# The SSD branch's output product moved into the mLSTM's forward part, one tile a step; an output stage of two groups

**Profiler page.** One profiled execution on the slowest core, in us unless ns is written; L12 is line 12 of the kernel. 1 busy time (PEld: TensorE's weight loads), 2 busy tenths in 40 slices (PEclk: granted clock), 3 DMA queues, 4 the chain that ended last, 5 costly groups with the idle time before them and its releaser, 6 DMA issues. The chain is left out here.

```text
span 991.9 us, 14499 instructions; the slowest of 8 cores (980.2 to 991.9 us)
## 1 busy us (share of the span) xinstructions
PE 865.7 (87%) x5579; PEld 765.7 (77%) x5579; DVE 539.7 (54%) x921; ACT 443.9 (45%) x906; POOL 153.9 (16%) x134
## 2 busy tenths in 40 slices
PE   3599999997998999899779786688599698999997
PEld 1269999986996878788678785578489687889885
DVE  2444448667131020144466543468666748999997
ACT  4334342222112121133745433277594457767774
POOL 0401000000000000240120002032136411111110
PEclk9799999998999999999889897899889898999999
DMA  8832435546349122279426848843166425666670
GB/s 256 287 127 93 141 124 173 166 119 226 119 152 254 43 74 97 91 207 203 145 48 146 206 119 231 187 112 97 43 193 196 138 75 189 217 232 233 214 253 27
DMA packets 85092, 155.05 MB, mean 156 GB/s; under 512 B 6784, under 2 KB 53776, under 8 KB 84768
## 3 DMA queue, kind: packets, MB, share of 16 engines
q1 hardware_dynamic: 81120, 138.49, 47.7%
q0 software_dynamic: 3904, 15.63, 4.1%
HBM read 137.32 MB, written 16.77 MB: 155 GB/s over the span
## 5 line engine op out<-in xcount | busy, mean ns | idle before, releaser
L266 PE MATMUL acc_mx<-uh,wh 128*128 128x274 f32 x288 | 92.3, 320 | 19.0 <-ACT wh L245 9.7
L250 DVE TENSOR_TENSOR wl<-raw,wh 128x1024 fp32r<-128x1024 f32 x36 | 51.8, 1438 | 78.3 <-ACT wh L245 77.2
L266 PE MATMUL acc_mx<-ul,wh 128*128 128x274 f32 x288 | 86.6, 301 | 0.0
L266 PE MATMUL acc_mx<-uh,wl 128*128 128x274 f32 x288 | 86.5, 300 | 0.0
L374 PE MATMUL acc<-uh,wh 128*128 128x402 f32 (+2 forms) x328 | 80.0, 347 | 1.1 <-issue 1.1
L374 PE MATMUL acc<-ul,wh 128*128 128x402 f32 (+2 forms) x328 | 78.5, 342 | 0.0
L374 PE MATMUL acc<-uh,wl 128*128 128x402 f32 (+2 forms) x328 | 78.2, 341 | 0.0
L266 PEld LDWEIGHTS acc_mx<-uh,wh 128*128 128x128 f32 x288 | 57.7, 200 | 23.1 <-issue 12.0
L1012 ACT ACTIVATE wh<-raw 128x1024 fp32r<-128x1024 f32 x22 | 23.3, 1060 | 111.7 <-DMA raw<-in_w_in_ch 91.6
L2809 PE MATMUL acc_o<-a_hi,wh_o 128*128 128x274 f32 x192 | 59.6, 310 | 14.1 <-DVE a_lo L2835 10.9
L374 PEld LDWEIGHTS acc<-uh,wh 128*128 128x128 f32 x328 | 59.4, 190 | 14.6 <-issue 14.6
(11 more groups left out here) (438 smaller groups left out, 2171.1 us busy)
## 6 DMA issues: line engine op xcount, KB each, us to landing
raw<-in_w_in_ch SPq DMA_DIRECT2D x53, 512.0 KB, 7.5
raw_u<-in_w_up SPq DMA_DIRECT2D x44, 512.0 KB, 5.0
raw<-in_w_ada SPq DMA_DIRECT2D x38, 512.0 KB, 6.7
raw<-in_w_o SPq DMA_DIRECT2D x24, 512.0 KB, 4.4
raw_d<-in_w_down SPq DMA_DIRECT2D x22, 512.0 KB, 5.8
ul_room<-scr_lines SPq DMA_DIRECT2D x24, 256.0 KB, 8.4
scr_xbc<-branch POOLq DMA_DIRECT2D x10, 576.0 KB, 8.9
slab<-scr_xbc SPq DMA_DIRECT2D x9, 640.0 KB, 9.2
```

What stands on the lines that cost most here:

```text
L250: dve.tensor_tensor(mx["wl"][:, n % MIX_RING, :, :], mx["raw"][:, n % RING, :, :], mx["wh"][:, n % MIX_RING, :, :].bitcast(F32), ALU.subtr ...
L266: m = pe.matmul(mx["acc"][:, n % 2, 0:M], w, mx[x][:, kt, cols], start=(kt == 0 and j == 0), stop=(kt == KD - 1 and j == 2))
```

**Old kernel.**

| | before |
|---|---|
| median of 3 runs | 995.21 us (990.77 to 999.86) |
| the profiled execution's own time | 993.95 us |
| its span on the slowest core | 991.9 us |
| spans of the eight cores | 980.2 to 991.9 us |
| mean granted PE clock of the cores | 0.941 to 0.951 |
| busy share of PE, DVE, ACT, POOL | 87%, 54%, 45%, 16% |

**Computes.**

```python
y = y_f + _flip(y_b) + lp['ssd_d'][:, None] * xs
y = rmsnorm(y.reshape(b, l, SSD_D_INNER) * jax.nn.silu(z), lp['ssd_norm'])
y_ssd = y @ lp['w_o_ssd']
...
h_f, C_f, n_f, m_f = mlstm_chunked(q, k, v, ...)
h_b, C_b, n_b, m_b = mlstm_chunked(_flip(q), _flip(k), _flip(v), ...)
hm = rmsnorm(h_f + _flip(h_b), lp['ml_norm'].reshape(ML_HEADS, ML_DV))
hm = hm.reshape(b, l, ML_V_WIDTH) * jax.nn.sigmoid(o)
y_ml = hm @ lp['w_o_ml']
g_ssd, g_ml = _split(gates, (D_MODEL, D_MODEL))
out = (jax.nn.sigmoid(g_ssd) * y_ssd + jax.nn.sigmoid(g_ml) * y_ml) @ lp['w_out']
...
h = h + gate1 * mix
u = rmsnorm(h, lp['norm_ffn']) * (1.0 + scale2) + shift2
```

**Modification.**

- The SSD branch's eight output tiles become tiles `MT` to `MB - 1` of the same interleaved row as the input projection's. The gate's tiles are made in steps 0 to 7 (before: 1, 3, ..., 15), step 8 splits the SSD operand into the place of the projection's input, and steps 9 to 16 make one output tile each. DVE multiplies each by the inverse root (`rstd_y`), whose squares are summed in steps 1 to 4, and writes it over the SSD branch.
- The mLSTM's gate is opened (sigmoid) at the end of the forward part.
- `out_proj` has two groups of eight. POOL multiplies the SSD product by its gate and adds it to the first group's result. In the first group DVE now has the merge, the shifts and the split of each tile; `w_out`'s first three tiles are accumulated together, one k-slice after another.
- Rings: four weight slots in `out_proj` in place of three; the low parts are shared out 10 to DVE and 6 to POOL (before 12 and 12).

```diff
-ML_STEPS = (1, 3, 5, 7, 9, 11, 13, 15)
+ML_STEPS = (0, 1, 2, 3, 4, 5, 6, 7)
+
+SPLIT_STEP, OUT_STEPS = 8, (9, 10, 11, 12, 13, 14, 15, 16)
...
     for kt in range(4 * half, 4 * half + 4):
+        if n == MT:
+            pe.wait_ge(mx["b_lo"], kt + 1)
...
         def tile_at(w):
+            if w in OUT_STEPS:
+                return MT + OUT_STEPS.index(w)
...
+                if w in SQUARE_STEPS:
+                    for q in squares_of(w):
+                        pe.wait_ge(sq_ready, q + 1)
+                        pe.matmul(ss_y, const(k, "ones"), sq_y[:, q % 2, :], start=(q == 0), stop=(q == KD - 1),
+                                  skip_group_check=True).then_inc(sq_done, 1)
...
-                if w == U + 4:
+                if w == SPLIT_STEP:
                     mix_out(act, mx, MT - 1)
+                    for q in range(KD):
+                        act.activation(mx["uh"][:, q, MIX_COLS], branch[:, 0, q, :], ACT.Copy, scale=col(k, "ssd_norm", q)
+                                       ).then_inc(mx["b_hi"], 1)
...
+            act.wait_ge(mx["out"], MT)
+            act.activation(mx["gate"][:, :, :], mx["gate"][:, :, :], ACT.Sigmoid)
...
+            def branch_out(n):
+
+
+                dve.wait_ge(mx["done"], n + 1)
+                dve.wait_ge(mx["out"], n)
+                dve.wait_ge(rstdy_ready, 1)
+                dve.tensor_tensor(branch[:, 0, n - MT, :], mx["acc"][:, n % 2, 0:M], rstd_y, ALU.mult
+                                  ).then_inc(mx["out"], 1)
...
-                if tile_at(w) is not None and tile_at(w) + 1 < MT:
-                    mix_low(dve, mx, tile_at(w) + 1)
+                tile = tile_at(w)
+                if tile is not None and tile + 1 < MB:
+                    mix_low(dve, mx, tile + 1)
+                if w == SPLIT_STEP:
+                    for q in range(KD):
+                        dve.wait_ge(mx["b_hi"], q + 1)
+                        dve.scalar_tensor_tensor(out=mx["ul"][:, q, MIX_COLS], in0=branch[:, 0, q, :],
+                                                 scalar=col(k, "ssd_norm", q),
+                                                 in1=mx["uh"][:, q, MIX_COLS].bitcast(F32), op0=ALU.mult,
+                                                 op1=ALU.subtract).then_inc(mx["b_lo"], 1)
+                if tile is not None and tile > MT:
+                    branch_out(tile - 1)
...
-        NT3, WS = 3 * KD, 3
+        NT3, WS, JOINT = 2 * KD, 4, 3
...
+            pool.wait_ge(gate_open, 1)
+            for q in range(KD):
+                pool.tensor_tensor(gate_ssd[:, q, :], gate_ssd[:, q, :], branch[:, 0, q, :], ALU.mult).then_inc(gated, 1)
+            low(pool, POOL_LOWS[0])
             for i in range(NT3):
...
+                if i < KD:
+                    pool.wait_ge(gated, KD)
+                    pool.wait_ge(out_done, i + 1)
+                    y = merged[:, i, 0:SEL], merged[:, i, SEL + GRID_W:SEL + GRID_W + WIN]
                     for dst, t in zip(y, (slice(0, SEL), slice(SEL, M))):
-                        m = pool.tensor_tensor(dst, dst, tm[:, q % 2, t], ALU.add)
+                        m = pool.tensor_tensor(dst, dst, gate_ssd[:, i, t], ALU.add)
                     m.then_inc(merged_ready, 1)
...
             weight(0)
             operand(0)
-            weight(1)
-            act.activation(gate_ml[:, :, :], gate_ml[:, :, :], ACT.Sigmoid).then_inc(gate_open, 1)
             act.wait_ge(gate_s_in, 16)
             act.activation(gate_ssd[:, :, :], gate_ssd[:, :, :], ACT.Sigmoid).then_inc(gate_open, 1)
+            weight(1)
+            weight(2)
...
+            for kt in range(KD):
+                for i in range(KD, KD + JOINT):
+                    if kt == 0:
+                        weights_ready(i)
+                    if i == KD:
+                        pe.wait_ge(a_lo, KD + kt + 1)
+                    products(i, kt)
...
-                elif gi == 1:
-                    dve.wait_ge(gate_ready, q + 1)
                     if q >= 2:
-                        dve.wait_ge(merged_ready, q - 1)
-                    link(dve.tensor_tensor(tm[:, q % 2, :], y, gate_ssd[:, q, :], ALU.mult))
-                    dve.sem_inc(tm_ready, 1)
-                    dve.sem_inc(out_done, 1)
-                    if q >= 2:
-                        operand_step(2, q - 2)
+                        operand_step(1, q - 2)
                     if q:
                         moved(q - 1)
```

More of the change, by code:

```diff
@@ L100 @@
 MZ, MQ, MO, MS, MG, MT = 0, 8, 12, 20, 28, 36
+MB = MT + KD
 SCAN_COLS = ((0, 0, W1), (1, O0, OUTER // 2), (2, O0 + OUTER // 2, OUTER // 2))
@@ L169, in build @@
               "wh": wh, "wl": wl, "uh": uh, "ul": ul, "room": room}
-        for n in ("w_hi", "w_lo", "done", "out"):
+        for n in ("w_hi", "w_lo", "done", "out", "b_hi", "b_lo"):
             mx[n] = nc.alloc_semaphore(f"mx_{n}")
@@ L228, in flat_stripe @@
     return stripe(mx, n).rearrange("p a b -> p (a b)")
+MIX_COLS = slice(S0, S0 + M)
 def mix_load(sp, a, mx, n):
@@ L236, in mix_load @@
         sp.wait_ge(mx["w_lo"], n - RING + 1)
[L237 removed]
+    src = a["w_in_ch"][NT + n] if n < MT else a["w_o"][KD + n - MT] if n < MB else a["w_o"][n - MB]
     sp.dma_start(mx["raw"][:, n % RING, :, :], src).then_inc(mx["raw_in"][n % RING], 16)
@@ L261, in mix_product @@
             pe.wait_ge(mx["out"], n - 1)
-    cols = slice(S0, S0 + M)
     for kt in range(4 * half, 4 * half + 4):
+        if n == MT:
+            pe.wait_ge(mx["b_lo"], kt + 1)
         wh, wl = mx["wh"][:, n % MIX_RING, kt, :], mx["wl"][:, n % MIX_RING, kt, :]
         for j, (w, x) in enumerate(((wh, "uh"), (wh, "ul"), (wl, "uh"))):
-            m = pe.matmul(mx["acc"][:, n % 2, 0:M], w, mx[x][:, kt, cols], start=(kt == 0 and j == 0),
+            m = pe.matmul(mx["acc"][:, n % 2, 0:M], w, mx[x][:, kt, MIX_COLS], start=(kt == 0 and j == 0),
                           stop=(kt == KD - 1 and j == 2))
@@ L2276, in mlstm_forward @@
         qw = slab[:, at:at + 2 * D].rearrange("p (d h i t) -> p d h i t", d=2, h=2, i=4)
+        at += 2 * D
+        rstd_y = slab[:, at:at + M]
+        sq_y = mx["ob"]
         sc = ctx.enter_context(nc.psum_tensor("sc_m", [P, 2, 4, C], F32))
@@ L2280, in mlstm_forward @@
         num = ctx.enter_context(nc.psum_tensor("num", [P, 2, 512], F32))
+        ss_y = last[:, 0:M]
         (s2_ready, exp_done, sc_done, wm_done, qw_done, num_done, h_copied, vw_ready,
@@ L2287, in mlstm_forward @@
         qm_ready, = open_sems(nc, "qm_ready")
-        gated, pick_done, em_sel, snap_ready, clamped = open_sems(
-            nc, *["m_" + n for n in ("gated", "pick_done", "em_sel", "snap_ready", "clamped")])
+        gated, pick_done, em_sel, snap_ready, clamped, sq_ready, sq_done, log_y, rstdy_ready = open_sems(
+            nc, *["m_" + n for n in ("gated", "pick_done", "em_sel", "snap_ready", "clamped", "sq_y", "sq_y_done", "log_y",
+                                     "rstd_y")])
         block = ctx.enter_context(nc.Block(no_gpsimd_drain=True))
@@ L2302, in mlstm_forward, with squares_of @@
         misc_at = {name: n for n, name in enumerate(uses)}
+        SQUARE_STEPS = (1, 2, 3, 4)
+        def squares_of(w):
+            return (2 * (w - 1), 2 * (w - 1) + 1)
         def turned(c, j):
@@ L2441, in _ @@
                             shared((name, cc))
+                        else:
+                            pe.wait_ge(log_y, 1)
                         for i in range(4):
@@ L2480, in _ @@
                 tile = tile_at(w)
-                if tile is not None and tile + 1 < MT:
+                if tile is not None and tile + 1 < MB:
                     mix_high(act, mx, tile + 1)
+                if w in SQUARE_STEPS:
+                    for q in squares_of(w):
+                        if q < 2:
+                            j = MG - MS + MO - MQ - MIX_OUT + q
+                            act.wait_ge(mx["stored"][j % MIX_OUT], mix_stored(j))
+                        else:
+                            act.wait_ge(sq_done, q - 1)
+                        act.activation(sq_y[:, q % 2, :], branch[:, 0, q, :], ACT.Square).then_inc(sq_ready, 1)
                 if r == 2 and c + 1 < NC:
@@ L2503, in _ @@
                     m.then_inc(misc_used, 1)
-                if tile is not None:
+                if tile is not None and tile < MT:
                     mix_out(act, mx, tile - 1)
-                if w == U + 4:
+                if w == SPLIT_STEP:
                     mix_out(act, mx, MT - 1)
+                    for q in range(KD):
+                        act.activation(mx["uh"][:, q, MIX_COLS], branch[:, 0, q, :], ACT.Copy, scale=col(k, "ssd_norm", q)
+                                       ).then_inc(mx["b_hi"], 1)
                 if r == 3 and 1 <= c <= NC:
@@ L2513, in _ @@
                                         scale=1.0 / DV))
+                    if cc == 0:
+                        act.wait_ge(sq_done, KD)
```

(125 more changed lines are left out.)

21 lines of the change are left out of this document (5 added, 16 removed).

**Estimate beforehand.** Two limits were said to alternate: DVE, for which PE waits in the forward part, and mostly PE in the output stage. Minus 25 there, plus 16 in the forward part, gave minus 9 to 10 us: 985 us, range 974 to 998.

**Outcome.** The kernel now needs 0.63% more time.

The kernel after took 1002.58 us (median of 7 runs, 999.24 to 1004.46), the kernel before beside it 995.21 us (median of 7). The ratio is 1.0063, with a 95% interval of 1.0040 to 1.0087: slower by a little over half a per cent. One of the seven runs of before, at 1074.99 us, was disturbed and is left out of the ratio, as such runs are in every comparison here.

What follows compares the result with a forecast made beforehand.

Steps and rivals of the forecast that it cites:

- five more tiles in steps 0 to 11: Forward part, steps 0 to 11: five added tiles, 15 us, against about 9 us of only partly usable gaps: plus 10.
- The tail, three more tiles: Forward part's tail: three tiles enter PE's idle time, but DVE, setting its length, gets three lows and five multiplies: plus 6.
- The output stage, "25 saved": Output stage, 103 us before: eight tiles (24 us) and the SSD work leave; about 78 us remain, 25 saved.
- the first group would become DVE's: Output stage, first group: shifts, merge, split and low parts about 4 us a tile on DVE; about 52 us with late start.
- The joint start of the last product's first three tiles: Output stage, last product: starting jointly hides some of the wait for its operand; no separate size given.
- The rival that the forecast named: DVE's program order lengthens the forward part 30 us, POOL's late gate costs 5: about 1005 us; over 1% slower had 0.13.

**Why the prediction was wrong.**

The forecast was 985 us (974 to 998), from an output stage 25 us shorter and a forward part 16 us longer. Measured were 1002.6 us against 995.2, from an output stage 21.2 us shorter and a forward part 27.2 us longer.

**The main cause.** To make room for the eight output tiles in steps 9 to 16 of the forward part, the change puts the gate's eight tiles into steps 0 to 7, one a step, and with them the squares and the split. There PE had next to no free time: it was idle 3.2 us in 36.7. The stretch up to the product of step 9 grew from 36.7 to 53.4 us, 16.7 of the 27.2. With the gate's tiles moved there and nothing else changed, the kernel before went to a ratio of 1.0104, and that stretch grew by 9.9 us; with nearly all work of the output tiles left out of the kernel after, the forward part still took 93.6 us against 76.0. The tiles came out of places where they cost little: the tiles' absence from steps 9 to 16 shortened that stretch by 1.9 us in the median (39.7 to 37.8), for eighty matmuls.

By these runs the 27.2 us divide so: 8.3 for the place of the gate's tiles alone, 9.6 for the output tiles' products and weight preparation, and 9.3 that are left over, most of them the squares and the split (next paragraph). That last share is a difference between runs; neither the squares nor the split was tried alone.

**The step that failed: five more tiles in steps 0 to 11 against 9 us of gaps, "plus 10".** Measured to the end of the last product, which takes in half of one more tile, it was 21.6 us. Four things were wrong in it. The gaps were counted over all twelve steps, while most tiles were added where there were hardly any: the first nine steps had 3.2 us, and the longest gap of the scan steps, 2.8 us, came behind them. The 9 us were also too many: on the slowest core 2.7 of them lie ahead of the first score, and between it and the end of the last product PE was idle 6.0 us. The squares were named as work that the forward part gains, but the sum had no term for them: the stretch of each of the steps 1 to 4 is 0.9 us longer in the kernel after than with the gate's tiles moved alone, 3.7 us in all. And the split's 3.4 us on DVE were not charged: PE waits 2.75 us for their start, and step 8 is 2.4 us longer. Behind step 9 the steps grew by 5.2 us, and with the output tiles' weight preparation left out, by 2.3.

**The tail, three more tiles, "plus 6".** It took 5.5 us, but the reason given, DVE's low parts and multiplies rather than PE's products, is only in part what the runs show. With the weight preparation of the output tiles left out (ACT's high parts and DVE's low parts, the multiplies kept), the tail fell from 27.1 to 21.7 us, the 21.6 of before; with their products left out instead, to 23.8. So the low parts, with ACT's high parts, were the larger share, the multiplies by themselves cost next to nothing, and the products were not free. That the size came out is partly luck.

**The output stage, "25 saved", to about 78 us.** The forecast counted from the last transposes to the last sum of squares, 103.3 us; on the slowest core that took 81.1 us after (745.7 to 826.8), so 22 us were saved where 25 had been forecast. In the windows of the stage PE's busy time fell by 26.4 us (87.10 to 60.69), and its idle time grew by 5.3 (12.4 to 17.7). That the first group would become DVE's, about 52 us with its late start, held: from the last transposes to the end of the last slice's split it took 49.7 us (745.7 to 795.4). The late start is POOL's, which multiplies the whole gate and makes a low part before it adds the first tile's products; ACT's and DVE's shifts wait for that:

```profile
757.28 7.82 POOL L2767 TENSOR_TENSOR gate_ssd<-gate_ssd,branch 128x274 f32<-128x274 f32 x8 [6.60 <-ACT gate_ssd L2819]
768.45 0.22 ACT L2795 ACTIVATE branch<-merged 128x18 f32<-128x18 f32 x1 [7.46 <-POOL merged L2777]
769.10 1.01 DVE L2913 SCALAR_TENSOR_TENSOR branch<-merged,place,branch 128x256 f32<-128x256 f32 x2 [2.75 <-ACT branch L2796]
```

From there DVE's shifts, merge, split and low part come at 3.66 us a tile at their steadiest, where PE needs 3.0, and PE waits for them. What followed was too small in the sum: it took 31.4 us (795.4 to 826.8), where 78 less 52 leaves 26. The joint start of the last product's first three tiles had been hoped to hide some of the wait for the operand. It hid next to nothing, since PE needs the second and third tile's low parts before it can go on: it stood 3.85 and 4.75 us, and only 6 of the product's 192 matmuls had started when the last slice was ready. With the third tile's low part made first, the stage was 2 us shorter on cores of like clock, and the kernel took 1002.0 us.

**The rival that the forecast named.** It was that DVE, in program order, has the low parts, the split and the scaling between the scan's steps, so that the forward part grows by 30 us. The size was nearly met, 27.2, but not the cause: 8.5 us went when the output tiles' weight preparation was left out, and step 8, with the split, is 2.4 us longer, which together is less than half (the scaling was not tried alone). The rest of the first nine steps' growth was PE's own work.

**The eight tiles themselves.** For the moved 192 matmuls, about 24 us of PE, the forward part paid 9.6 us by the run that left nearly all of their work out. The squares and the split come with these tiles, and with all that is left over they make 18.9 us, still a little under the 21.2 that the output stage gave back; the 8.3 us of the gate's tiles, which had to move out of their way, turned this into a loss. That is arithmetic on the runs: a kernel that keeps the one without the other was not tried.

**What to carry to other kernels.**

Idle time has an address. Before work is moved into a stage's gaps, list the waits of the engine step by step and put each moved instruction against the gap of its own step; a total over the stage hides here that the first nine steps had 3.2 us and the rest 15.5. When room for new work is made by shifting old work, price the shift by itself; a one-line version of the kernel before shows it (here 1.0% slower). And when several tiles are accumulated together to hide an operand's arrival, the weights of all of them have to be there before PE can go on to the second slice.

**What the hardware showed that was not expected.**

Leaving PE work out can make the rest of PE's work slower. With the output tiles' products left out, PE's busy time at a clock of 0.50 (1.2 GHz) rose from 10.2 to 19.7 us in the forward part (medians of the cores, one execution each), and the 16 scan matmuls of a step, which take 2.0 us at a clock of 1.00 (2.4 GHz), took up to 3.8 in step 9. With the weight preparation left out too it was 17.0 us. The same is seen at the joint start, in windows of the kernel after, whose clock is the third number from the end:

```profile
787.00:790.00 3.00, 0.01 (x1) 0.00 (x0) 2.67 (x6) 0.94 (x3) 3.00 (x3) 0.93 0.84 268
790.00:793.00 3.00, 1.02 (x3) 0.73 (x3) 2.41 (x4) 0.58 (x3) 2.04 (x3) 0.50 0.29 91
793.00:796.00 3.00, 0.00 (x0) 0.00 (x0) 2.35 (x5) 1.73 (x3) 0.06 (x1) 0.50 0.91 328
...
799.00:802.00 3.00, 3.00 (x23) 3.00 (x22) 0.00 (x0) 0.00 (x0) 0.00 (x0) 0.86 1.04 389
802.00:805.00 3.00, 3.00 (x25) 3.00 (x25) 0.00 (x0) 0.00 (x0) 0.00 (x0) 1.00 0.47 187
```

The clock falls within the first of two waits, of 3.85 and 4.75 us, and the matmuls behind them start 0.23 us apart instead of 0.13, until the clock is back at 799.8 us. The Trainium skill (TensorE: Matmul & The Clock Gate, HAM oscillation — how this bites in real kernels) describes this, a wait that lets the array be throttled again so that the next stretch of matmuls starts at half rate; the rows agree.

The same program also differs between cores, and not in this: PE's busy time at 0.50 in the output stage of the kernel after was 11 to 15 us on all eight. But on two cores, 4 and 5, the granted clock read 0.81 wherever it read 1.00 on the others, from 725 to 885 us of the span. Here are 23 us of the output stage's first group on core 4, then on core 0:

```profile
753.00:776.00 23.00, 20.86 (x146) 20.36 (x145) 18.45 (x34) 11.62 (x26) 13.26 (x17) 0.81 0.44 138
750.00:773.00 23.00, 18.77 (x143) 17.98 (x141) 18.27 (x33) 11.83 (x26) 13.26 (x17) 1.00 0.45 144
```

At 0.81 the output stage's matmuls of 274 columns started 0.141 us apart in place of 0.127, and the stage took 80.5 and 81.8 us against 77.5 to 79.9 on the other six. In the run with the third tile's low part first it was so on four cores, 2 to 5. What decides it was not tried.
